# Computing the attention values with tokens on the partitions, and activating gates as they arrive, in a three-block layer kernel

### Which function is being tuned?

```python
def even_mixer(y, w_in, w_pool, pool_scale, conv_w, w_out):
    proj = y @ w_in
    u_a, gate_b, gate_c, h_c, z = jnp.split(proj, ...)
    ...
    out = jnp.concatenate([a, bo], axis=-1) * jax.nn.silu(z)
    return out @ w_out

def odd_mixer(y, cos, sin, w_in, b_in, sinks, w_out, b_out):
    proj = y @ w_in + b_in
    q, k, v, z = jnp.split(proj, ...)          # v: 128 channels (2 heads of 64)
    q = partial_rotary(q.reshape(b, s, N_HEADS, HEAD_DIM), cos, sin)
    k = partial_rotary(k.reshape(b, s, N_KV_HEADS, HEAD_DIM), cos, sin)
    attn = sliding_window_gqa_sinks(q, k, v, sinks)
    return (attn * jax.nn.silu(z)) @ w_out + b_out

def second_block(...):
    for layer in range(DEPTH_2):
        y = rms_norm(h, norm_g[layer])
        h = h + (even_mixer(y, ...) if layer % 2 == 0 else odd_mixer(y, ...))
    return rms_norm(h, final_norm_g)
```

### What was edited?

In the even layer and the odd layer, the gates that `proj_first` makes for the first half of the tokens go through Silu as they leave PSUM; before, four of them (even) and two (odd) left as a copy, and Silu ran on them in place after `turn`. In the odd layer the values are computed by `proj_tm` with 128 columns, straight into the layout that attention reads; VectorE takes the eight tiles out and adds the bias as a row. Before, `proj_cm` made them, ScalarE took them out with the bias, TensorE transposed them after the first query block, and ScalarE took them out again. The products for the keys' rotation now stand behind the value projection, where they stood ahead of it. The programs of the other engines follow (their `run(proj_cm(1))` for the values is `run(proj_tm(128))`), and one DMA for the bias row is added.

```diff
 # TensorE, even layer
             proj_first([(("z2_ps", 8 + m - m % 2, m % 2), w2[:, 5120 + 128 * m:5248 + 128 * m],
-                         lambda half, m=m: [("z2", 8 + m - m % 2, m % 2, 1) if half else ("z2_raw", m)]) for m in range(4)],
+                         lambda half, m=m: [("z2", 8 + m - m % 2, m % 2, half)]) for m in range(4)],
                        "ev", lambda: turn_half("ev", xs, 1), 4)
...
 # TensorE, odd layer
             run(proj_cm("z2o_ps", (), w2, 1664, 1, pb, lambda _, half: [("z2o", 3, half)], base=3))
+            run(proj_tm("v2_ps", (), w2, 1152, 128, pb, lambda tile: [("v2", tile)]))
             for half in range(2):
                 rope_mm(("k", half), KA, half, [("k2", half)], pb)
-            run(proj_cm("v2_ps", (), w2, 1152, 1, pb, lambda _, half: [("v2c", half)]))
             for half in range(2):
                 bank = take(pb, ("swap_ps", half), ("ksw", half))
...
                 run(proj_cm("q2_ps", (m,), w2, 128 * m, 1, pb, lambda _, half: [("q2", m, half)]))
-                if m == 0:
-                    for hf in range(2):
-                        bank = take(pb, ("v2_tp", hf), ("v2", hf))
-                        w.wait_ge("v2c", hf)
-                        for j in range(4):
-                            t = tp(psum[:, bank, tile_of(j)], V2T[:, tile_of(4 * hf + j)])
-                        t.then_inc(*w.up("v2_tp", hf))
...
 # ScalarE, even layer
-            def z_first(half, m):
-
-                if half:
-                    return z_ev(8 + m - m % 2)(m % 2, 1)
-                w.wait_ge("z2_ps", 8 + m - m % 2, m % 2, 0)
-                e.activation(OUT[:, 8 + m, half_of(0)], ps_of("z2_ps", 8 + m - m % 2, m % 2, 0), ACT.Copy).then_inc(
-                    *w.up("z2_raw", m))
-
-            def ev_turn():
-                turn_half("ev", 1, lambda kb: col("norm_g_2", kb), [("o1_ps", 1, 7)])
-                w.wait_ge("z2_raw", 3)
-                for m in range(4):
-                    o = OUT[:, 8 + m, half_of(0)]
-                    e.activation(o, o, ACT.Silu).then_inc(*w.up("z2", 8 + m - m % 2, m % 2, 0))
-            first = [lambda half, m=m: z_first(half, m) for m in range(4)]
-            weave((proj_first(first, ev_turn, 4), 1, True),
+            first = [lambda half, m=m: z_ev(8 + m - m % 2)(m % 2, half) for m in range(4)]
+            weave((proj_first(first, lambda: turn_half("ev", 1, lambda kb: col("norm_g_2", kb), [("o1_ps", 1, 7)]), 4), 1, True),
                   (ln_half(1), 2, True))
...
 # ScalarE, odd layer
-            def zo_first(half, m):
-
-                if half or m == 2:
-                    return z_ev(m, half)
-                w.wait_ge("z2o_ps", m, 0)
-                e.activation(Z2[:, m, half_of(0)], ps_of("z2o_ps", m, 0), ACT.Identity,
-                             bias=col("b_in_odd_2", 10 + m)).then_inc(*w.up("z2o_raw", m))
-
             def od_turn():
                 turn_half("od", 1, lambda kb: col("norm_g_2", 8 + kb), [("x_used", "o2_ps", 1, 1, 1, 3)])
-                w.wait_ge("z2o_raw", 1)
-                for m in range(2):
-                    o = Z2[:, m, half_of(0)]
-                    e.activation(o, o, ACT.Silu).then_inc(*w.up("z2o", m, 0))
...
-            weave((proj_first([k_ev] + [lambda half, m=m: zo_first(half, m) for m in range(3)], od_turn, 3), 1, True),
+            weave((proj_first([k_ev] + [lambda half, m=m: z_ev(m, half) for m in range(3)], od_turn, 3), 1, True),
                   (od_norm(1), 2, True))
...
-            def v2c(_, half):
-                w.wait_ge("v2_ps", 0, half)
-                e.activation(V2T[:, half_of(half)], ps_of("v2_ps", 0, half), ACT.Identity, bias=col("b_in_odd_2", 9)).then_inc(
-                    *w.up("v2c", half))
-            run(proj_cm(1, v2c))
+            run(proj_tm(128))
...
-                if m == 0:
-                    for hf in range(2):
-                        w.wait_ge("v2_tp", hf)
-                        e.activation(V2.rearrange("p a b -> p (a b)")[:, half_of(hf)], ps_of("v2_tp", hf), ACT.Copy).then_inc(
-                            *w.up("v2", hf))
...
 # VectorE, odd layer
+            def v2_ev(tile):
+                w.wait_ge("v2_ps", tile)
+                w.wait_ge("od_cst")
+                e.tensor_tensor(V2[:, tile, :], psum[:, book.bank("v2_ps", tile), 0:128], vb2, A_).then_inc(
+                    *w.up("v2", tile))
+            run(proj_cm(5))
+            run(proj_tm(128, v2_ev))
             for half in range(2):
                 rope(("k", half), KA, half, 1.0)
```

More of the change, by code:

```diff
@@ L21 @@
     "b1_proj": "glu_b glu_a za_ps v_ps q_ps k_ps zc_ps ga_ps att_pj gc_ps conv_pj o1_ps",
-    "b2_proj": "u2_ps z2_ps gc_ps2 hc_ps gb_ps o2_ps k2_ps z2o_ps v2_ps v2_tp q2_ps o3_ps pool_ps rope_ps swap_ps",
+    "b2_proj": "u2_ps z2_ps gc_ps2 hc_ps gb_ps o2_ps k2_ps z2o_ps v2_ps q2_ps o3_ps pool_ps rope_ps swap_ps",
     "b3_proj": "dt_ps cv_ps zg_ps u_ps zs_ps gl_ps wo_ps pg_ps pp_ps",
@@ L26 @@
     "ln_act": "ln_sq ln_rt ln_silu o1_rt",
-    "b2_evac": "v2c v2 z2_raw z2o_raw z2 u2 gc2 k2 z2o ksw q2",
+    "b2_evac": "z2 u2 gc2 k2 z2o ksw q2",
     "dt_act_done": "dt_c dt_act dt_al dt_et dt_dec",
@@ L359, in build @@
         KA, KSW, V2, COS, SIN = view(72, S), view(76, S), view(80, 8, 128), view(84, S), view(88, S)
-        rot, band, swap = view(PH_AT, 128), view(PH_AT + 0.5, 256), view(PH_AT + 2.0, 128)
+        rot, band, vb2, swap = view(PH_AT, 128), view(PH_AT + 0.5, 256), view(PH_AT + 1.5, 128), view(PH_AT + 2.0, 128)
         sink, invf = view(PH_AT + 2.5, 16), view(PH_AT + 2.5 + 1 / 16, 16)
         ANG, ANGT, POSI = view(92, S), view(96, S), view(100, S).bitcast(I32)
-        V2T = view(100, S)
         RP = [view(92, 512), view(94, 512)]
@@ L887, in tensor_program @@
             proj_first([(("k2_ps", 0), w2[:, 1024:1152], lambda half: [("k2", half)])] +
-                       [(("z2o_ps", m), w2[:, 1280 + 128 * m:1408 + 128 * m], lambda half, m=m: [
-                           ("z2o_raw", m) if m < 2 and not half else ("z2o", m, half)]) for m in range(3)], "od", lambda: turn_half("od", xs, 1), 3)
+                       [(("z2o_ps", m), w2[:, 1280 + 128 * m:1408 + 128 * m], lambda half, m=m: [("z2o", m, half)])
+                        for m in range(3)], "od", lambda: turn_half("od", xs, 1), 3)
             run(proj_cm("z2o_ps", (), w2, 1664, 1, pb, lambda _, half: [("z2o", 3, half)], base=3))
+            run(proj_tm("v2_ps", (), w2, 1152, 128, pb, lambda tile: [("v2", tile)]))
             for half in range(2):
                 rope_mm(("k", half), KA, half, [("k2", half)], pb)
-            run(proj_cm("v2_ps", (), w2, 1152, 1, pb, lambda _, half: [("v2c", half)]))
             for half in range(2):
@@ L958, in values2 @@
                     w.wait_ge("t2_out", u, kb)
-                w.wait_ge("v2", 1)
+                w.wait_ge("v2", 7)
                 for kb in kbs:
@@ L1694, in scalar_program @@
                 w.wait_ge(*event)
-            for k, (dst, src) in enumerate(((rot, cst_in("rot")), (band, cst_in("band")),
+            for k, (dst, src) in enumerate(((rot, cst_in("rot")), (band, cst_in("band")), (vb2, row_in("v2")),
                                             (swap, cst_in("swap")), (sink, row_in("sinks")), (invf, cst_in("invf")))):
-                e.dma_start(dst, src).then_inc(*(w.landed("od_cst") if k == 4 else w.landed("od_cst", k)))
+                e.dma_start(dst, src).then_inc(*(w.landed("od_cst") if k == 5 else w.landed("od_cst", k)))
             def k_ev(half):
@@ L3330, in gpsimd_program @@
             run(proj_cm(1))
-            run(proj_cm(1))
+            run(proj_tm(128))
             run(proj_cm(8))
```

### Where does the old version spend its time?

How to read it: one execution, slowest core, us unless ns; L and a number is a source line. 1 busy time by engine, 2 the same in 40 slices (tenths; PEclk the granted TensorE clock), 3 DMA queues, 4 the chain that set the end, 5 groups by cost and what they waited for, 6 DMA issues and landing times.

```text
span 3180.0 us, 38359 instructions
## 1 busy us (share of the span) xinstructions
PE 3083.2 (97%) x15500; PEld 2462.9 (77%) x15500; DVE 1638.9 (52%) x2696; ACT 1155.5 (36%) x1970; POOL 972.2 (31%) x703
## 2 busy tenths in 40 slices
PE   8999989999999999999999989999999999999998
PEld 7776668888878888777887756788788888788877
DVE  6979651025546654242342488576745555533436
ACT  3125543222341121113332286455546323332334
POOL 2211001232417784115421212311011134342522
PEclk9999989999999999999999999999999999999999
DMA  4110001112322232113331111431111243433322
GB/s 135 47 33 21 14 14 40 47 60 106 128 66 85 85 113 85 47 50 139 120 97 46 40 35 46 133 95 34 27 47 43 81 119 98 139 133 113 103 76 106
DMA packets 251057, 242.18 MB, mean 76 GB/s; under 512 B 15360, under 2 KB 197888, under 8 KB 249856
## 3 DMA queue, kind: packets, MB, share of 16 engines
q1 hardware_dynamic: 230384, 197.10, 20.5%
q10 hardware_dynamic: 20496, 42.63, 3.9%
HBM read 200.96 MB, written 38.73 MB: 75 GB/s over the span
## 4 chain that ended last, share of the span: by engine, by line
PE 86%; DVE 5%; ACT 4%; DMA 2%; POOL 1%; issue 1%; SPq 0%; ACTq 0%; POOLq 0%; DVEq 0%
PE psum L562 24%; PE psum L564 23%; PE psum L563 23%; PE psum L568 3%; DMA arena<-in_w_in 1%; PE psum L729 1%; PE psum L755 1%; DVE arena L2890 1%; PE psum L866 1%; PE psum L1205 1%; PE psum L1156 1%; PE psum L1155 1%; POOL WS L3189 1%; PE psum L938 1%; PE psum L962 1%
## 5 line engine op out<-in xcount | busy, mean ns | idle before, releaser
L3189 POOL TENSOR_TENSOR WS<-arena,WS 128x1024 fp32r<-128x1024 f32 x279 | 696.9, 2503 | 1761.7 <-ACT WS L1221 1761.6
L562 PE MATMUL psum<-XH,WS 128*128 128x512 f32 x2608 | 1038.9, 398 | 26.6 <-DVE XL L2298 10.5
L564 PE MATMUL psum<-XH,WS 128*128 128x512 f32 x2608 | 1017.8, 390 | 0.0
L563 PE MATMUL psum<-XL,WS 128*128 128x512 f32 x2608 | 1017.2, 390 | 0.0
L562 PEld LDWEIGHTS psum<-XH,WS 128*128 128x128 f32 x2608 | 490.5, 188 | 148.6 <-issue 16.3
L564 PEld LDWEIGHTS psum<-XH,WS 128*128 128x128 f32 x2608 | 490.3, 188 | 104.3
L563 PEld LDWEIGHTS psum<-XL,WS 128*128 128x128 f32 x2608 | 490.9, 188 | 99.5 <-issue 3.1
L1221 ACT ACTIVATE WS<-arena 128x1024 fp32r<-128x1024 f32 x279 | 292.9, 1058 | 715.1 <-PE psum L564 273.2
L562 PE MATMUL psum<-WS,XH 128*128 128x512 f32 x960 | 379.8, 396 | 20.3 <-POOL WS L3189 7.0
L563 PE MATMUL psum<-WS,XH 128*128 128x512 f32 x960 | 375.7, 391 | 0.0
L564 PE MATMUL psum<-WS,XL 128*128 128x512 f32 x960 | 375.4, 391 | 0.0
(11 more groups left out here) (300 smaller groups left out, 3100.1 us busy)
## 6 DMA issues: line engine op xcount, KB each, us to landing
arena<-in_w_in SPq DMA_DIRECT2D x85, 512.0 KB, 3.9
arena<-in_w_out SPq DMA_DIRECT2D x48, 512.0 KB, 3.5
arena<-in_w_in_even SPq DMA_DIRECT2D x48, 512.0 KB, 4.2
arena<-in_w_out_even SPq DMA_DIRECT2D x32, 512.0 KB, 3.3
h_spill<-arena ACTq DMA_DIRECT2D x24, 512.0 KB, 3.1
arena<-s_table SPq DMA_DIRECT2D x8, 1536.0 KB, 6.8
arena<-in_w_in_odd SPq DMA_DIRECT2D x18, 512.0 KB, 3.8
s_table<-arena SPq DMA_DIRECT2D x32, 256.0 KB, 2.9
```

The source lines that it names most:

```text
L562: e.matmul(ps, wh, xh, start=start, stop=False)
L563: e.matmul(ps, wh, xl, start=False, stop=False)
L564: return e.matmul(ps, wl, xh, start=False, stop=stop)
L3189: e.tensor_tensor(lo, raw(book.raw_of.get(("w", u), 0), kbs, n), hi.bitcast(F32), SUB).then_inc(*w.up("w_lo", u))
```

### How long did it take before?

| what | before |
|---|---|
| median of 3 runs | 3181.95 us (3181.82 to 3182.82) |
| profiled execution: time, span | 3181.82 us, 3180.0 us |
| TensorE matmuls (PE): busy | 3083.2 us, 97% of the span |
| TensorE weight loads (PEld): busy | 2462.9 us, 77% |
| VectorE (DVE), ScalarE (ACT), GpSimd (POOL): busy | 1638.9, 1155.5, 972.2 us |
| mean granted TensorE clock | 0.988 of full speed |
| chain that ended last, by engine | PE 86%, DVE 5%, ACT 4%, DMA 2% |

### Did it help?

The kernel now needs 0.75% more time.

| | before | after |
|---|---|---|
| median of 6 runs | 3181.06 us | 3205.74 us (3203.19 to 3208.53) |
| ratio after / before | | 1.0075, 95% interval 1.0064 to 1.0086 |
| profiled execution: time, span | 3181.82 us, 3180.0 us | 3210.39 us, 3208.6 us |

The change makes the kernel 24.7 us slower. The forecast was 43 us slower: the right way, too large, with the measured time at the lower edge of the range.

What follows compares the result with a forecast made beforehand. TensorE, 97% busy, was taken to bound the kernel; 29.4 (projection) - 1.0 (transposes gone) + 5.2 (rotation) + 6.4 + 2.6 (table loads) = 42.6 us on 3181.95. Predicted 3225 us, between 3205 and 3238.

Steps and rivals of the forecast that it cites:

- the price of a short pass: Value projection on TensorE: 192 passes of 128 columns at an estimated 0.21 us, 40.3 us for 10.9, so +29.4 us.
- The rotation: Odd layer's keys: value projection no longer hides VectorE's 6.0 us of work, about 5 us shows, +5.2 in the sum.
- The gates: Silu between the norm's square roots adds table loads: five on the even path, +6.4 us, two in the odd, +2.6.
- The rival of the forecast: Projection still takes 10.9 us, loads and rotation fall into idle gaps, only 1.0 us saved: 3181 us; chance of same 0.03.

### Why was the prediction right in its direction and wrong in its size?

**The main cause.** The change slows the kernel by 24.7 us (3181.06 to 3205.74), and the largest single cause is the value projection itself: 192 short passes, each with its own weight load, start 0.1115 us apart and take 21.4 us, where 48 passes of 512 columns, 0.2265 us apart, took 10.9 us. That is 10.5 us on the engine that bounds the kernel. Most of the rest are waits that the change opens on the same engine, and the slower clock behind them: about 5 us where the keys' rotation is no longer hidden, and about 10 us in the traces at the two layers' starts, where Silu stands between the square roots. The value part alone (projection and rotation) made the kernel 15.3 us slower, the gates' part alone 8.5 us.

**The step that failed: the price of a short pass.** The forecast said that a pass of 128 columns costs an estimated 0.21 us, 29.4 us more in all. It set this between 0.13 us, from eight transposes that took 1.03 us together, and 0.25 us, from a weight load of 0.188 us and a quarter of a long pass's distance back to back, and chose nearer the upper bound without a row that shows it. The passes cost 0.1115 us, under the lower bound, and the term was 10.5 us: 18.9 us too much, all of the 18 us by which 42.6 exceeds 24.7. The length of a load's record is not its price: loads started 0.111 us apart while each lasted 0.19 us. The lower bound was misread in the same way: the 1.03 us hold the whole record of the last transpose, 0.27 us, while the starts are 0.109 us apart. That the load and not the stream sets the distance was shown by cutting the passes in two: 64 columns also started 0.111 us apart at the full clock. The trace of the kernel before held the answer: 32 transposes in a row, each with a load of 128 columns, took 3.65 us, 0.114 us each, and 16 passes of the third block that load 128 columns and stream a single one took 1.84 us. It is not a fixed price of every pass either, since 12 passes with loads of 64 columns took 0.88 us.

The Trainium skill, in "TensorE: Matmul & The Clock Gate", section "LDWEIGHTS (loading the stationary operand)", gives the time of a load in ns as its columns divided by 1.2; by that an estimate for 128 columns is 107 ns. The trace agrees at the full clock (0.111 us between starts); at half the clock they were 0.213 us apart, so there the measurement decides.

**The rotation: the wait was right, its size came out by luck.** The forecast said that the projection had hidden 6.0 us of VectorE's work on the keys' rotation, of which about 5 us (5.2 in its sum) would show. TensorE waited 3.27 us only, because VectorE did the work in 3.9 us (one addition that had taken 2.77 us took 0.69), and the swap, the small product behind the wait, took 3.65 us for 1.88 at half the granted clock: 5.0 us together. With the rotation put back ahead of the values the wait was gone, and the kernel stood 17.8 us above before in place of 24.7; 5.25 us of that difference lie in this stretch of the traces.

**The gates: right in kind, near in sum by luck.** The forecast counted seven more table loads in the even layer, five of them on the path, 6.4 us, and two in the odd layer, 2.6 us: 9.0 us. With the gates' part alone the kernel took 8.5 us more. The trace shows seven loads of 1.28 us ahead of the transposes of the even layer's second half, and 5.5 us lost there. The waits grew from 3.9 to 8.3 us, which is three loads and little more: the last three stand between 888 and 896 us, where TensorE waits. Most of the rest came from the transposes behind the waits, of which the last 29 took 5.37 us for 4.72. In the odd layer the trace shows four more loads and 4.7 us lost. Two of these loads stand in the last stretch, but a part of them fell into time in which TensorE was still at work, so the wait grew by 1.65 us only; the other 2.9 us came from the transposes behind it, which took 6.33 us for 3.39 at a granted clock of 0.51. The forecast had no term for the clock.

The Trainium skill, in "ScalarE: Activation LUTs", section "What ACT_TABLE_LOAD costs", gives 1283 ns for the load and about 1380 ns for a drain with every switch. The load agrees (1.28 us); no drain shows here, as a square root started 1.30 us after its load did (891.41 to 892.71 us), so there the measurement decides.

**What the forecast left out.** The stretch from the first query block to the third block got 1.8 us shorter. Most of it is the clock: behind a wait of 2.0 us at the attention's start the granted clock was 0.61 in the kernel before, and behind one of 2.3 us it was 1.00 in the changed kernel. And the third block, whose code is the same, got a wait of 2.5 us for VectorE in the changed kernel and in all five variants of it that keep the new values, and not in the kernel before or with the gates' part alone. It starts the passes behind it 2.3 us later. The kernel's text offers a reason that was not tried: the values now take eight PSUM banks in turn where they and their transposes took four, which moves the third block's transposes to other banks of the same ring of eight.

The rival of the forecast, no change because short passes cost no more in all and the loads and the rotation fall into idle gaps, is refuted by the two parts: the values' part alone (short passes and rotation) made the kernel 15.3 us slower and the gates' part alone 8.5 us, with intervals clear of 1.

**What stays open.** At half the clock the transposes and the swap lost 4.7 us in the odd layer and at the swap together. With spare passes put into the waits, so that TensorE did not idle, they ran at full speed (3.39 and 1.96 us), and still the kernel took 3205.17 us, no different from the changed one; the third block came out 2.1 us longer in that trace than in the changed kernel's. So the clock explains where those microseconds lie, but its share in the 24.7 us of the whole is not settled.

### What carries over to other kernels?

Read the price of a pass from the distance between starts in a row of like instructions, also for weight loads: a record that lasts longer than the distance only shows a pipeline. Before a projection is turned around so that the streamed side gets short, count its loads: here a stream of 512 columns hid a load of 128 columns, and with streams of 128, 64 or a single column the pass cost the load, 0.11 us at the full clock. When work is moved ahead of or behind a long product, ask which other engine's work that product was covering, and when a function is put among others on ScalarE, count the table loads up to the next thing that TensorE waits for.

### What did the runs show of the hardware that was not expected?

- TensorE's granted clock fell to half with no idle time in the trace: in an unbroken row of 64-column passes it was 1.00 up to 1698 us and 0.50 from 1700 to 1710 us, and the passes then started 0.213 us apart for 0.111. An unbroken row of 128-column passes kept 1.00 over 18 us.
- The clock behind a short wait is not fixed by the wait: after the same 2.5 us of idling it was 0.64 in one kernel's window and 1.00 in another's. After the same 3.18 us the odd layer's 29 transposes took 6.33 us in the changed kernel, 6.22 with the gates' part alone and 4.75 with the rotation ahead.
- The third block, whose code no experiment touched, took from 0.4 us less to 5.6 us more, by trace. Gains of a few microseconds in one stretch need the time of the whole program beside them.
